# A seven-product feed-forward in a hybrid decoder layer: the first units of the up projection in another order, behind four constant matmuls

## The diff under test

Four matmuls of a constant tile run on TensorE before the sums of squares. The identity matrix and the second weight tile are loaded earlier, and one later weight load moves up. ScalarE's squares of the second half of x stand behind the copies of the first operands. ScalarE and VectorE get a written-out order for units 0 to 6, in which the root, the scalings, the splits of weights and activations and the c11 add of pair 0 stand elsewhere; from unit (0,3) on the loop is as before. The count that VectorE's splits of the activations wait for follows the new order.

```diff
@@ -64,6 +64,7 @@
        + [(p, j) for p in range(2, PAIRS) for j in PAIR_ORDER])
 UP_UNITS = len(SEQ)
 UNIT_OF = {pj: n for n, pj in enumerate(SEQ)}
+WARM = 4
 DOWN_ORDER = (4, 5, 7, 6, 1, 3, 2)
 DOWN_GROUPS = (PAIRS + 1) // 2
 ALL_UNITS = UP_UNITS + len(DOWN_ORDER) * DOWN_GROUPS
@@ -325,6 +326,7 @@
         b_op = [None] + [at_b(f"b_op{j}", [P, 2, KH, HALF], F32R) for j in range(1, 8)]
         sq_of = [region(ra_base + j * 4 * tile_bytes, w_base)(f"sq_of{j}", [P, KT, HALF]) for j in (6, 5)]
         t2_f = region(ra_base + 3 * 4 * tile_bytes, w_base)("t2_f", [P, KH, HALF])
+        warm = region(ra_base + 3 * 4 * tile_bytes, w_base)("warm", [P, HALF])
         at_x = region(x_base, ra_base)
         xs = [at_x(f"xs{q}", [P, KH, HALF]) for q in range(4)]
         at_x = region(x_base, ra_base)
@@ -1077,6 +1079,7 @@
                 out_t, a, b_t = xs[2], xs[2], t2_f
             nc.vector.tensor_tensor(out_t[:], a[:], b_t[:], ALU.subtract).then_inc(f["x_t"], 1)
 
+        RIGHT_HI_ORDER = (1, 2, 5, 6, 7, 3, 4)
         right_of = {1: xs[0], 2: xs[2], 3: xs[3], 4: xs[2], 5: xs[0], 6: t2_f, 7: xs[1]}
 
         def act_right(act, j, c):
@@ -1097,8 +1100,7 @@
 
         def dve_right(dve, j):
             for c in range(2):
-                n = 2 * PAIR_ORDER.index(j) + c
-                dve.wait_ge(f["b_hi"], n + 1)
+                dve.wait_ge(f["b_hi"], 2 * RIGHT_HI_ORDER.index(j) + c + 1)
                 k = slice(2 * c, 2 * c + 2)
                 nc.vector.tensor_tensor(b_op[j][:, 1, k, :], right_of[j][:, k, :], b_op[j][:, 0, k, :].bitcast(F32),
                                         ALU.subtract).then_inc(f["b_lo"], 1)
@@ -1121,6 +1123,9 @@
             mm.then_inc(s_unit, 1)
 
         def pe_up(pe):
+            pe.wait_ge(s_ones, 2)
+            for i in range(WARM):
+                nc.tensor.matmul(ps[3][:, 0:HALF], warm[:, 0:P], warm[:], start=True, stop=True, skip_group_check=True)
             pe_sums(pe, 0)
             pe_rstd(pe, 0)
             pe_sums(pe, 1)
@@ -1155,26 +1160,46 @@
                 act_squares(act, q, c)
             window_hi(act, 0)
             act_root(act, 0)
-            for q in (1, 3):
-                for c in range(2):
-                    act_squares(act, q, c)
-                    act_right(act, {1: 1, 3: 2}[q], c)
-                if q == 1:
-                    window_hi(act, 1)
+            window_hi(act, 1)
+            act_right(act, 1, 0)
+            act_squares(act, 1, 0)
+            act_right(act, 1, 1)
+            act_squares(act, 1, 1)
+            act_squares(act, 3, 0)
+            act_right(act, 2, 0)
+            act_squares(act, 3, 1)
+            act_right(act, 2, 1)
             act_root(act, 1)
             nc.scalar.activation(one["turn2"][:], ones[:], ACT.Silu)
-            for n in range(UP_UNITS):
+
+            def right(j):
+                for c in range(2):
+                    act_right(act, j, c)
+
+            window_hi(act, 2)
+            act_m1_out(act, 0)
+            right(5)
+            window_hi(act, 3)
+            right(6)
+            window_hi(act, 4)
+            window_hi(act, 5)
+            window_hi(act, 6)
+            right(7)
+            window_hi(act, 7)
+            right(3)
+            act_gate(act, 0, "11")
+            act_m6_out(act, 0)
+            window_hi(act, 8)
+            right(4)
+            act_m5_out(act, 0)
+            act_store(act, 0, 1)
+            for n in range(UNIT_OF[0, 3], UP_UNITS):
                 p, j = SEQ[n]
                 act_tail(act, n)
                 window_hi(act, n + 2)
                 act_tail_stores(act, n)
-                if n == 1:
-                    act_m1_out(act, 0)
-                elif j == 2 and p > 1:
+                if j == 2 and p > 1:
                     act_m1_out(act, p)
-                if 1 <= n <= 5:
-                    for c in range(2):
-                        act_right(act, PAIR_ORDER[n + 1], c)
                 act_tail_last(act, n)
                 if j == 6:
                     act_gate(act, p, "11")
@@ -1193,71 +1218,73 @@
 
         def dve_up(dve):
             nc.vector.memset(ones[:], 1.0).then_inc(s_ones, 1)
+            nc.vector.memset(warm[:], 1.0).then_inc(s_ones, 1)
             dve.wait_ge(s_const, 16)
+            window_lo(dve, 0)
             dve_rstd(dve, 0)
             dve_scale(dve, 0)
-            window_lo(dve, 0)
             dve_right(dve, 1)
             dve_scale(dve, 2)
+            dve_rstd(dve, 1)
             window_lo(dve, 1)
             dve_right(dve, 2)
-            for n in range(UP_UNITS):
+            window_lo(dve, 2)
+            dve_scale(dve, 1)
+            dve_scale(dve, 3)
+            dve_x_t(dve, 1)
+            dve_c11(dve, 0)
+            window_lo(dve, 3)
+            dve_x_t(dve, 2)
+            dve_s1(dve, 0)
+            dve_s3(dve, 0)
+            dve_s2(dve, 0)
+            dve_right(dve, 6)
+            window_lo(dve, 4)
+            dve_right(dve, 5)
+            window_lo(dve, 5)
+            dve_x_t(dve, 3)
+            window_lo(dve, 6)
+            dve_right(dve, 7)
+            dve_s4(dve, 0)
+            window_lo(dve, 7)
+            dve_right(dve, 3)
+            dve_x_t(dve, 4)
+            dve_h(dve, 0, "11")
+            window_lo(dve, 8)
+            dve_right(dve, 4)
+            dve_s1(dve, 1)
+            dve_s3(dve, 1)
+            dve_s2(dve, 1)
+            dve_store(dve, 0, 1)
+            for n in range(UNIT_OF[0, 3], UP_UNITS):
                 p, j = SEQ[n]
-                if n == 0:
-                    window_lo(dve, n + 2)
-                    dve_rstd(dve, 1)
-                    dve_scale(dve, 1)
-                    dve_scale(dve, 3)
-                    dve_x_t(dve, 1)
-                    dve_x_t(dve, 2)
-                elif n == 1:
-                    dve_s1(dve, 0)
-                    dve_s3(dve, 0)
-                    window_lo(dve, n + 2)
-                    dve_s2(dve, 0)
-                    dve_right(dve, 6)
-                elif n == 2:
-                    window_lo(dve, n + 2)
-                    dve_right(dve, 5)
-                elif n == 3:
-                    window_lo(dve, n + 2)
-                    dve_x_t(dve, 3)
-                    dve_right(dve, 7)
-                else:
-                    dve_tail(dve, n)
-                    if j == 6:
...
-                    if j == 6:
-                        dve_s4(dve, p)
-                        dve_h(dve, p, "11")
-                        if p == 0:
-                            dve_right(dve, 3)
-                    if j == 5:
-                        if p == 0:
-                            dve_x_t(dve, 4)
-                            dve_right(dve, 4)
-                        dve_store(dve, p, 1)
-                    if j == 7 and p + 1 < PAIRS:
-                        dve_s1(dve, p + 1)
-                        dve_s3(dve, p + 1)
-                        if p == 0:
-                            dve_s2(dve, 1)
...
-                        dve_down_sum(dve, n + 3)
+                dve_tail(dve, n)
+                if j == 6:
+                    dve_c11(dve, p)
...
+                dve_tail_stores(dve, n)
+                if j == 6:
+                    dve_s4(dve, p)
+                    dve_h(dve, p, "11")
+                if j == 5:
+                    dve_store(dve, p, 1)
+                if j == 7 and p + 1 < PAIRS:
...
+                if n >= UP_UNITS - 2:
+                    dve_down_sum(dve, n + 3)
 
         def sp_raw(sp, p, what):
             if p < PAIRS:
@@ -1291,11 +1318,11 @@
             sp_x(sp, 0, 1)
             sp_x(sp, 2, 0)
             sp_x(sp, 2, 1)
+            sp.dma_start(ident[:], ident_d).then_inc(s_const, 16)
             sp_raw(sp, 0, 1)
-            sp.dma_start(ident[:], ident_d).then_inc(s_const, 16)
+            sp_raw(sp, 0, 2)
             sp_x(sp, 1, 0)
             sp_x(sp, 1, 1)
-            sp_raw(sp, 0, 2)
             sp_x(sp, 3, 0)
             sp_x(sp, 3, 1)
             sp_raw(sp, 1, 1)
@@ -1306,8 +1333,9 @@
                 sp.dma_start(dst[:], src).then_inc(s_const2, 16)
             for n in range(2, UP_UNITS):
                 p, j = SEQ[n]
-                if p == 0 and j in (6, 7):
-                    sp_raw(sp, 1, {6: 3, 7: 4}[j])
+                if p == 0 and j == 6:
+                    sp_raw(sp, 1, 3)
+                    sp_raw(sp, 1, 4)
                 if (p, j) == (0, 4):
                     sp_raw(sp, 2, 3)
                 if p > 1 and j == 2:
```

More of the change, by code:

```diff
@@ L1195, in dve_up @@
             nc.vector.memset(ones[:], 1.0).then_inc(s_ones, 1)
+            nc.vector.memset(warm[:], 1.0).then_inc(s_ones, 1)
             dve.wait_ge(s_const, 16)
+            window_lo(dve, 0)
             dve_rstd(dve, 0)
             dve_scale(dve, 0)
-            window_lo(dve, 0)
             dve_right(dve, 1)
             dve_scale(dve, 2)
+            dve_rstd(dve, 1)
             window_lo(dve, 1)
             dve_right(dve, 2)
```

(66 more changed lines are left out.)

## What the kernel has to compute

```python
x = x + 0.5 * swiglu(rms_norm(x, ffn1_norm), w_gate, w_up, w_down)     # seven-product feed-forward
x = x + hybrid_mixer(rms_norm(x, mix_norm), ...)
x = x + 0.5 * swiglu(rms_norm(x, ffn2_norm), ...)
return rms_norm(x, final_norm)

def rms_norm(x, g):
    return x * lax.rsqrt(jnp.mean(x * x, axis=-1, keepdims=True) + RMS_EPS) * g

def swiglu(h, w_gate, w_up, w_down):
    return (jax.nn.silu(h @ w_gate) * (h @ w_up)) @ w_down
```

## Baseline

| | before |
|---|---|
| three runs, median (lowest to highest) | 1107.24 us (1107.21 to 1108.91) |
| the profiled execution | 1109.73 us; span of its slowest core 1107.9 us |
| spans of the 8 cores | 1097.5 to 1107.9 us, granted clock 0.975 to 0.980 |
| TensorE matmuls, weight loads | 93%, 77% of the span |
| VectorE, ScalarE | 67%, 46% |
| DMA | mean 182 GB/s |

### One profiled run, no edit

The page is one execution under the profiler, slowest core; times in us unless marked ns, Lnnn a source line. Parts: engine busy times, 40 slices in busy tenths (PEclk is TensorE's granted clock), DMA queues, the critical chain, the costliest instruction groups (busy, mean ns, idle before and its releaser), DMA issues. The chain is left out here.

```text
span 1107.9 us, 12455 instructions; the slowest of 8 cores (1097.5 to 1107.9 us)
## 1 busy us (share of the span) xinstructions
PE 1033.3 (93%) x4706; PEld 852.1 (77%) x4706; DVE 744.6 (67%) x910; ACT 508.9 (46%) x661; POOL 41.3 (4%) x26
## 2 busy tenths in 40 slices
PE   6939899999999999999899999959989999999997
PEld 6827788888888888887678887748868778877775
DVE  1666776667666766754455467367997566799886
ACT  3424444444344434441112233235675556778775
POOL 0000000000000000000000002130030000200000
PEclk9969999999999999999999999979999999999999
DMA  9002643554354344598995964422314335799995
GB/s 273 7 20 76 205 156 114 171 171 150 98 190 170 118 149 152 169 314 270 332 323 187 285 210 151 170 96 76 114 57 133 127 102 189 233 336 326 328 332 192
DMA packets 56532, 201.51 MB, mean 182 GB/s; under 512 B 6424, under 2 KB 6936, under 8 KB 56216
## 3 DMA queue, kind: packets, MB, share of 16 engines
q1 hardware_dynamic: 56472, 200.71, 54.7%
HBM read 159.79 MB, written 40.89 MB: 181 GB/s over the span
## 5 line engine op out<-in xcount | busy, mean ns | idle before, releaser
L1118 PE MATMUL ps<-b_op,w_hi 128*128 128x512 f32 x1232 | 386.3, 395 | 22.7 <-DVE gu L877 17.6
L1118 PEld LDWEIGHTS ps<-b_op,w_hi 128*128 128x128 f32 x1232 | 235.0, 191 | 73.4 <-issue 21.6
L1118 PE MATMUL ps<-b_op,w_lo 128*128 128x512 f32 x616 | 242.9, 394 | 0.0
L1386 PE MATMUL ps<-hid_in,w_hi 128*128 128x512 f32 x616 | 192.5, 394 | 9.3 <-DMA hid_in<-hidden_d 6.8
L1386 PEld LDWEIGHTS ps<-hid_in,w_hi 128*128 128x128 f32 x616 | 116.6, 190 | 35.9 <-issue 11.6
L1118 PEld LDWEIGHTS ps<-b_op,w_lo 128*128 128x128 f32 x616 | 117.6, 191 | 25.0
L1386 PE MATMUL ps<-hid_in,w_lo 128*128 128x512 f32 x308 | 121.0, 393 | 0.0
L809 DVE TENSOR_TENSOR w_lo<-w_raw,w_hi 128x1024 fp32r<-128x1024 f32 (+1 forms) x54 | 67.0, 1240 | 68.5 <-ACT w_hi L802 68.4
L802 ACT CAST w_hi<-w_raw 128x1024 fp32r<-128x1024 f32 (+1 forms) x54 | 54.9, 1017 | 126.3 <-PE ps L1118 94.5
L1386 PEld LDWEIGHTS ps<-hid_in,w_lo 128*128 128x128 f32 x308 | 58.7, 190 | 12.4
L597 DVE TENSOR_TENSOR w_lo<-w_raw,w_hi 128x1024 fp32r<-128x1024 f32 x43 | 57.7, 1347 | 14.3 <-ACT w_hi L585 13.6
(11 more groups left out here) (453 smaller groups left out, 1720.7 us busy)
## 6 DMA issues: line engine op xcount, KB each, us to landing
hidden_d<-store SPq DMA_DIRECT2D x77, 512.0 KB, 4.7
hid_in<-hidden_d SPq DMA_DIRECT2D x77, 512.0 KB, 5.3
w_raw<-w_stream SPq DMA_DIRECT2D x64, 512.0 KB, 5.9
w_raw_last<-w_stream SPq DMA_DIRECT2D x38, 512.0 KB, 17.8
w_raw_late<-w_stream SPq DMA_DIRECT2D x28, 512.0 KB, 17.8
w_raw<-up_stream SPq DMA_DIRECT2D x27, 512.0 KB, 4.6
up_raw<-up_stream SPq DMA_DIRECT2D x17, 512.0 KB, 4.3
xs<-x_t SPq DMA_DIRECT2D x8, 512.0 KB, 10.9
```

The costliest lines, as they stand in the source:

```text
L1118: mm = nc.tensor.matmul(out_t[:, g * HALF:(g + 1) * HALF], wt[n % SLOTS][:, w], b_op[j][:, hl, k, :], start=(opens and k == 0 and i == 0), ...
L1386: mm = nc.tensor.matmul(down_out(i, m), wt[n % SLOTS][:, w], h[:, hl, :], start=(p == 0 and a == 0), stop=(p == PAIRS - 1 and a == 2), ski ...
```

## Expected

It took VectorE to bound the first 120 us and TensorE the rest. 1107.2 - 11 (c11 add moved in VectorE's order, net of new waits) - 6 (higher clock at the start) = 1090 us, range 1081 to 1099.

## Timing with the edit

New time over old: 0.9905, so faster.

The changed kernel takes 0.9905 times the time of the kernel before (95% interval 0.9878 to 0.9931), about 1096.7 us against 1107.24 (0.9905 x 1107.24). The profiled execution took 1094.51 us, with core spans of 1083.3 to 1092.7 us; their mean is 1088.5 us, 14.1 less than before (1102.6). The plain median of its 11 runs is 1104.7 us: in some runs the cores of one die had a lower clock, which the ratio leaves out, and where every run was so (in four of the six experiments and in the kernel before beside them) the text gives start times in the first 130 us and the mean span of the other die's four cores, 1106.3 us in the kernel before. Of the six runs behind the ratio five took 1094.0 to 1097.3 us, the sixth 1104.7.

The account below looks back on a forecast made before the run.

Parts of the forecast that it names:

- the first term: Before the fourth product: moving the c11 add earlier in VectorE's order saves 17.6 - 9 + 2.5 = 11 us net.
- the second term: At the start: constant matmuls while TensorE waits for x raise its clock and shorten the one-column sums, 6 us.
- a part would come back: After the fourth product: of the 17.63 us removed there, 9 us return as later TensorE waits.
- two new ones: Waits of about 4 us each, from operand splits of products 6 and 5 and ScalarE's late m6 copy.
- a restart at the lower clock: TensorE's slow restart after the long wait before the fourth product, counted as 2.5 us gained.
- I take 6 us: Gain assumed from the raised clock at the start, given 10 us if it holds and about none if it drops soon.
- case of no gain: Clock drops soon after both sums; first product starts about as before, since the second half's squares stand behind operand copies.
- slow case: Clock drops at once, second squares delay first product 3.4 us, late ScalarE copies cancel the gain: 1111 us, chance 0.03.
- the case in which the clock holds: Higher clock lasts through both sums of squares, so the first product starts 10 us earlier.
- the gain reaches the end: From 150 us on TensorE is full, so whatever is won earlier is kept to the kernel's end.

## Review

### Why the prediction was right, and which term of it was not

The prediction was 1090 us, 1081 to 1099, as the sum of 11 us from the order of VectorE and 6 us from a higher clock at the start. About 1096.7 us was measured (0.9905 times 1107.24), 10.5 us less than before; at an early place, the start of product 7 of pair 1, the mean of the cores was 13.6 us ahead. By these starts the first term brought 13.6 us, more than its 11, and the second nothing. With the second term at nothing the prediction's own sum is 1096.2 us, still in its range; that this is so close to the measured time is partly chance, for by the starts the first term was 2.6 us too small.

**The main cause is the place of one add.** In the kernel before, TensorE stood 17.6 us before the fourth product, for an add (c11) whose inputs had long been there but which stood behind scalings, splits and weight sums in VectorE's order. With this add alone moved forward in the kernel before, product 7 of pair 1 started 9.9 us earlier (mean of the cores: 119.2 us for 129.1), out of 13.6 us for the full change; with it put back late in the changed kernel, the wait returned at 17.3 us and 11.4 of the 13.6 us were lost.

**That a part would come back was right, but it was taken too large.** The prediction expected about 1 us of wait before the fourth product and two new ones of about 4 us further on, from the splits of products 6 and 5 and from the copy of m6, less 2.5 us for a restart at the lower clock that falls away. The trace has 1.1, 3.6 and 2.2 us, but the last is not new: the kernel before waited 2.25 us for the m6 copy. And the restart moved: product 6, behind its wait of 3.6 us, runs its first two matmuls in 1.19 us again. As a mean of the cores the way from the first product to the fourth became 16.2 us shorter (20.5 us for 36.7), that from the fourth to product 7 of pair 0 2.8 us longer (24.05 us for 21.25), where the prediction's terms give 5.5, and behind that nothing changed (32.7 us to product 7 of pair 1 for 32.8).

**"I take 6 us" for the clock is the step that failed.** It was a middle between two cases, 10 us if the higher clock held through both sums of squares and none if it fell soon. It fell: the granted clock is 0.58 from 10 to 20 us and 0.50 from there to 40, and the second 64 one-column matmuls took 13.81 us, the first 64 before the change 13.78. The first product started at 38.3 us as before (mean of the cores). Two parts of the change cancel there. The constant matmuls are worth about 3 us: without them the first product starts at 41.5 us. The order of ScalarE, with the squares of the second half behind the copies of the first operands, costs as much: with the squares first again it starts at 35.1 us, and the kernel takes 0.9859 times the time before. The prediction knew of that delay (3.4 us; TensorE's wait for the squares was 3.53, and with the squares first 3.2 us came back) and had it in its case of no gain and in its slow case, but took the likeliest value more than halfway towards the case in which the clock holds.

The Trainium skill, page "TensorE: Matmul & The Clock Gate", section "Part 1: The HAM clock gate", has the halved clock as the default that activity lifts. The trace agrees: right behind the constants 16 one-column matmuls took 1.95 us (one core, in the changed kernel with the c11 add put back late), and 3.41 us at the lower level.

**What the prediction missed** is a load. Behind the c11 add the next waits were the copies of m6 and m5 and then the c22 add, which needs product 7 of pair 0 and the m5 copy and stood behind weight sums that waited 4 us for the fourth weight tile of pair 1. That load stood late in SyncE's order, behind a store; VectorE waited for it in the kernel before as well (4.73 us), where TensorE hardly felt it. With the add and the m6 copy moved product 7 of pair 1 started as with the add alone (119.2 us both times); with that load moved ahead of the store as well it started 5 us earlier (114.1 us), and this kernel of three moves takes 0.9893 times the time before, as good as the full rewriting within the intervals. So the rest of the rewriting, the constant matmuls, the squares, the roots and the other order, brings nothing in sum that these runs can tell; the constants' 3 us are paid back by the squares.

**That the gain reaches the end was right.** At product 7 of pair 1 it was 13.6 us, in the mean span of the cores 14.1 us.

### What to carry to other kernels

When an engine with a fixed order is busy through a long wait of another, don't ask how to shorten its work: look whether the one operation that is waited for has its inputs already, and move it. Then follow the chain one wait further at a time: the next one may be on another engine, and the one behind it a load that stood just as late in its own queue and was hidden by the waits ahead of it, so a single move can show nothing until its partner is made. A gain and a loss of the same size in one rewriting hide each other in the time; the start of one chosen instruction, as a mean over the cores, showed 3 us that the intervals of the ratios left open.

### What the hardware showed that was not expected

- TensorE can be full and still be at its lower clock: from 30 to 40 us it was busy 10.00 of 10 us with one-column matmuls, at a granted clock of 0.50 throughout. The higher level, there behind 5.2 us of 128x512 matmuls of a constant, was lost during the one-column matmuls that followed (0.58 as a mean from 10 to 20 us).
- The granted clock reads 1.00 at the start of the trace before, in stretches where two 128x512 matmuls took 1.20 us, as they do at 0.50 later; only the durations tell. So a mean clock can fall (core 3: 0.977 before, 0.973 after) while the kernel becomes faster: for the first 40 us of this core the record has 1.00 before and 0.65 after, and the sums of squares ran no slower after.
